# A hybrid convolution and attention block: three more channel tiles of the conv gate features computed by seven products, and the head stage shortened

**Profiler page.** One profiled execution on the slowest core, in us unless ns is written; L12 is line 12 of the kernel. 1 busy time (PEld: TensorE's weight loads), 2 busy tenths in 40 slices (PEclk: granted clock), 3 DMA queues, 4 the chain that ended last, 5 costly groups with the idle time before them and its releaser, 6 DMA issues. The chain is left out here.

```text
span 1384.3 us, 18062 instructions
## 1 busy us (share of the span) xinstructions
PE 1345.1 (97%) x6506; PEld 1177.7 (85%) x6506; DVE 854.3 (62%) x1167; ACT 526.6 (38%) x973; POOL 727.0 (53%) x487
## 2 busy tenths in 40 slices
PE   9999999989999999998998999999999999999997
PEld 8888888868888888887886888888888888888886
DVE  5566555545776867879596945545446454464547
ACT  6422322234555655655245332322323223232143
POOL 5588788521222122334584393755737547475474
PEclk9999999999999999999999999999999999999999
DMA  6221212221111111112420121212111122121113
GB/s 183 62 62 54 59 49 57 57 61 32 31 31 46 46 31 31 32 45 76 121 71 23 46 77 43 64 45 68 58 41 61 50 63 68 30 61 55 59 54 122
DMA packets 128816, 80.58 MB, mean 58 GB/s; under 512 B 8816, under 2 KB 123504, under 8 KB 128752
## 3 DMA queue, kind: packets, MB, share of 16 engines
q1 hardware_dynamic: 128752, 79.73, 19.4%
HBM read 75.53 MB, written 4.19 MB: 58 GB/s over the span
## 5 line engine op out<-in xcount | busy, mean ns | idle before, releaser
L798 POOL TENSOR_TENSOR w_lo<-raw,w_hi 128x512 fp32r<-128x512 f32 x80 | 110.4, 1380 | 204.0 <-ACT w_hi L1174 204.0
L650 POOL TENSOR_TENSOR w_lo<-raw,w_hi 128x1024 fp32r<-128x1024 f32 x28 | 69.6, 2486 | 224.8 <-ACT w_hi L857 216.2
L1631 DVE TENSOR_TENSOR res<-res,ps 128x512 f32<-128x512 f32 x128 | 87.2, 686 | 59.9 <-PE ps L1802 59.9
L1800 PE MATMUL ps<-hid_hi,wd_hi 128*128 128x512 f32 x320 | 121.5, 380 | 0.1
L1801 PE MATMUL ps<-hid_lo,wd_hi 128*128 128x512 f32 x320 | 121.3, 379 | 0.0
L1802 PE MATMUL ps<-hid_hi,wd_lo 128*128 128x512 f32 x320 | 121.3, 379 | 0.0
L2093 PE MATMUL ps<-act_hi,w_hi 128*128 128x512 f32 x320 | 121.3, 379 | 0.0
L2094 PE MATMUL ps<-act_lo,w_hi 128*128 128x512 f32 x320 | 121.3, 379 | 0.0
L2095 PE MATMUL ps<-act_hi,w_lo 128*128 128x512 f32 x320 | 121.3, 379 | 0.0
L1800 PE MATMUL ps<-act_hi,w_hi 128*128 128x512 f32 x272 | 104.5, 384 | 0.0
L1801 PE MATMUL ps<-act_lo,w_hi 128*128 128x512 f32 x272 | 103.1, 379 | 0.0
(11 more groups left out here) (248 smaller groups left out, 3608.1 us busy)
## 6 DMA issues: line engine op xcount, KB each, us to landing
raw<-in_w_in SPq DMA_DIRECT2D x28, 512.0 KB, 3.8
raw<-in_w_in SPq DMA_DIRECT2D x48, 256.0 KB, 3.1
raw<-in_w_gate SPq DMA_DIRECT2D x40, 256.0 KB, 2.9
raw<-in_w_up SPq DMA_DIRECT2D x40, 256.0 KB, 3.2
raw_d<-in_w_down SPq DMA_DIRECT2D x20, 512.0 KB, 3.4
raw<-in_w_out SPq DMA_DIRECT2D x16, 512.0 KB, 3.9
xs<-in_x SPq DMA_DIRECT2D x8, 512.0 KB, 6.8
out<-rows SPq DMA_DIRECT2D x7, 512.0 KB, 2.7
```

Of the source, the lines that this page charges most:

```text
L650: pool.tensor_tensor(w_lo[:, slot], raw[:, slot], fp(w_hi[:, slot]), ALU.subtract).then_inc(w_lo_s, 1)
L798: pool.tensor_tensor(wide(ring(w_lo, n)), src, fp(wide(ring(w_hi, n))), ALU.subtract).then_inc(pl_s, 1)
L1631: dve.tensor_tensor(tile, tile, bank, ALU.add).then_inc(add_s, 1)
L1800: pe.matmul(bank, w_h(t), hi, start=(t == 0), stop=False)
```

**Old kernel.**

| what | value |
|---|---|
| median of three runs | 1387.37 us (1385.63 to 1391.14) |
| the profiled execution's own time | 1386.09 us |
| its span in the profile | 1384.3 us |
| TensorE (PE) busy | 1345.1 us, 97% |
| VectorE (DVE) busy | 854.3 us, 62% |
| ScalarE (ACT) busy | 526.6 us, 38% |
| GpSimd (POOL) busy | 727.0 us, 53% |
| mean granted TensorE clock | 0.991 |

**Computes.**

```python
proj = jnp.einsum('bsd,de->bse', x, w_in[l])
q, k, v, cb, cc, ch, g_conv, g_attn = jnp.split(proj, SPLIT_POINTS, axis=-1)
y_conv = short_conv_mixer(cb, cc, ch, conv_w[l])
y_attn = sliding_window_attention(q, k, v, attn_sinks[l])
merged = jax.nn.sigmoid(g_conv) * y_conv + jax.nn.sigmoid(g_attn) * y_attn
mix = jnp.einsum('bse,ed->bsd', merged, w_out[l])
x = layer_norm(ALPHA * x + mix, ln1_g[l], ln1_b[l])
hid = jax.nn.silu(jnp.einsum('bsd,df->bsf', x, w_gate[l])) * jnp.einsum('bsd,df->bsf', x, w_up[l])
ffn = jnp.einsum('bsf,fd->bsd', hid, w_down[l])
x = layer_norm(ALPHA * x + ffn, ln2_g[l], ln2_b[l])
```

**Patch.** The pairs of gc with cb for the channel tiles 1, 3 and 5 move from the plain units of the head stage to the seven products of the conv stage, which now has fifteen pairs; tile 7 stays plain (PLAIN). The first three turns of the head stage then have 8 units, that is 64 steps, and their attention blocks come every 8 steps; the fourth keeps 96 steps. In the short turns the transposes stand at step 11 of their block and the value products at 15. The value rows of even turns get a buffer of their own, so that they are prepared in the turn before. ScalarE's head work no longer begins with a wait for the whole conv stage, and the order of softmax work, of the mixer's second half and of the sums of x (x_first, x_second) is set anew in the lists. The sums of x for the first token half move from the output projection to the last turn.

```diff
@@ -53,7 +53,10 @@
 COLS = {"q": COL_Q, "ga": COL_GA, "cc": COL_CC, "ch": COL_CH, "cb": COL_CB, "gc": COL_GC}
 
 
-CONV_PAIRS = [pair for k in range(NKV) for pair in (("cc", "ch", 2 * k), ("gc", "cb", 2 * k), ("cc", "ch", 2 * k + 1))]
+PLAIN = (3,)
+CONV_PAIRS = []
+for _j in range(DT):
+    CONV_PAIRS += [("cc", "ch", _j)] + ([("gc", "cb", _j)] if _j % 2 == 0 or _j // 2 not in PLAIN else [])
 NCP = len(CONV_PAIRS)
 
 
@@ -70,12 +73,12 @@
     return sum(max(conv_table(b).values()) for b in range(c)) + conv_table(c)[name]
 
 
-CONV_STEPS = conv_step(NCP - 1, "taps1")
+CONV_STEPS = conv_step(NCP - 1, "taps1" if CONV_PAIRS[-1][0] == "cc" else "hid1")
 
 
 HEAD_TILES = [(0, "q", 0), (0, "q", 1)]
 for _k in range(NKV):
-    HEAD_TILES += [(_k, "ga", 0), (_k, "ga", 1), (_k, "gc", 1), (_k, "cb", 1)]
+    HEAD_TILES += [(_k, "ga", 0), (_k, "ga", 1)] + ([(_k, "gc", 1), (_k, "cb", 1)] if _k in PLAIN else [])
     if _k < NKV - 1:
         HEAD_TILES += [(_k + 1, "q", 0), (_k + 1, "q", 1)]
 IN_TILES = PRO_TILES + len(HEAD_TILES)
@@ -84,12 +87,16 @@
 
 UNITS = [(0, 0), (0, 1), (1, 0), (1, 1)]
 for _k in range(NKV):
-    _i = 2 + 6 * _k
-    UNITS += [(_i, 0), (_i + 1, 0), (_i, 1), (_i + 1, 1), (_i + 2, 0), (_i + 2, 1), (_i + 3, 0), (_i + 3, 1)]
+    _i = HEAD_TILES.index((_k, "ga", 0))
+    UNITS += [(_i, 0), (_i + 1, 0), (_i, 1), (_i + 1, 1)]
+    if _k in PLAIN:
+        UNITS += [(_i + 2, 0), (_i + 2, 1), (_i + 3, 0), (_i + 3, 1)]
+        _i += 2
     if _k < NKV - 1:
-        UNITS += [(_i + 4, 0), (_i + 5, 0), (_i + 4, 1), (_i + 5, 1)]
+        UNITS += [(_i + 2, 0), (_i + 3, 0), (_i + 2, 1), (_i + 3, 1)]
 PRE = 4
-TURN_OF = 96
+STEP = [12 if _k in PLAIN else 8 for _k in range(NKV)]
+TURN_AT = [sum(8 * n for n in STEP[:_k]) for _k in range(NKV)]
 
 
 def kind_count(u):
@@ -105,11 +112,12 @@
     return 8 * (u + 1 - PRE)
 
 
-def block_at(b, later):
-    return TURN_OF * (b // NB) + 12 * (b % NB) + later
-
-
-LAST_TURN = TURN_OF * (NKV - 1)
+def block_at(b, later, later_of_short=None):
+    k = b // NB
+    return TURN_AT[k] + STEP[k] * (b % NB) + (later if STEP[k] == 12 else later_of_short or later)
+
+
+LAST_TURN = TURN_AT[NKV - 1]
 OUT_FROM = LAST_TURN + 64
 
 
@@ -124,8 +132,8 @@
 
 BLOCKS = range(NKV * NB)
 
-PE_STEPS = sorted([(block_at(b, 0), "scores", b) for b in BLOCKS] + [(block_at(b, 14), "turn", b) for b in BLOCKS]
-                  + [(block_at(b, 20), "values", b) for b in BLOCKS])
+PE_STEPS = sorted([(block_at(b, 0), "scores", b) for b in BLOCKS] + [(block_at(b, 14, 11), "turn", b) for b in BLOCKS]
+                  + [(block_at(b, 20, 15), "values", b) for b in BLOCKS])
 
 ACT_STEPS = scheduled(
     [(unit_end(u) + 0.1, "unit", u) for u in range(len(UNITS)) if HEAD_TILES[UNITS[u][0]][1] != "cb"],
@@ -134,37 +142,42 @@
     [(unit_end(last_unit(len(HEAD_TILES) - 2 + v)) + 0.2, "out_weight", v) for v in range(2)],
     [(out_end(v - 2) + 0.2, "out_weight", v) for v in range(2, DT)],
     [(block_at(b, 4.3), "exp", b) for b in BLOCKS],
-    [(block_at(b, 15.2), "turn", b) for b in BLOCKS],
-    [(block_at(b, 21.2), "values", b) for b in BLOCKS],
-    [(-30 if k == 0 else TURN_OF * k - 10.5, "keys", k) for k in range(NKV)],
-    [(-29 if k == 0 else TURN_OF * k + 9.5, "value_rows", k) for k in range(NKV)],
+    [(block_at(b, 15.2, 12.1), "turn", b) for b in BLOCKS],
+    [(block_at(b, 21.2, 16.1), "values", b) for b in BLOCKS],
+    [(-30 if k == 0 else block_at(NB * k - 1, 1.5), "keys", k) for k in range(NKV)],
+    [(-31 if k == 0 else TURN_AT[k] - 30.1, "value_rows", k) for k in range(NKV)],
     [(LAST_TURN + 14 + 4 * m, "mix_first", m) for m in range(6)],
     [(LAST_TURN + 63.8, "mix_first", m) for m in (6, 7)],
-    [(LAST_TURN + 94 + 1.3 * m, "mix_second", m) for m in range(6)],
+    [(LAST_TURN + 99.5 + 0.1 * m, "mix_second", m) for m in range(4)],
+    [(LAST_TURN + 105.4 + 0.1 * m, "mix_second", m) for m in (4, 5)],
     [(LAST_TURN + 112.4 + 0.1 * (m - 6), "mix_second", m) for m in (6, 7)])
 
 DVE_STEPS = scheduled(
     [(unit_end(u) + (0.2 if HEAD_TILES[UNITS[u][0]][1] == "cb" else 0.9), "unit", u) for u in range(len(UNITS))
      if HEAD_TILES[UNITS[u][0]][1] != "ga"],
     [(block_at(b, 1), "scores", b) for b in BLOCKS],
-    [(block_at(b, 8.2), "exp", b) for b in BLOCKS],
-    [(block_at(b, 16.2), "turn", b) for b in BLOCKS],
-    [(block_at(b, 22.2), "values", b) for b in BLOCKS],
-    [(-28 if k == 0 else TURN_OF * k - 7.5, "keys", k) for k in range(NKV)],
-    [(-27 if k == 0 else TURN_OF * k - 3.5, "bias", k) for k in range(NKV)],
-    [(-26 if k == 0 else TURN_OF * k + 10.2, "value_rows", k) for k in range(NKV)],
+    [(block_at(b, 8.2, 7.5), "exp", b) for b in BLOCKS],
+    [(block_at(b, 16.2, 13), "turn", b) for b in BLOCKS],
+    [(block_at(b, 22.2, 17.2), "values", b) for b in BLOCKS],
+    [(-28 if k == 0 else block_at(NB * k - 1, 4.5), "keys", k) for k in range(NKV)],
+    [(-27 if k == 0 else block_at(NB * k - 1, 8.5, 7.7), "bias", k) for k in range(NKV)],
+    [(-29 if k == 0 else TURN_AT[k] - 29.2, "value_rows", k) for k in range(NKV)],
     [(LAST_TURN + 14.8 + 4 * m, "mix_first", m) for m in range(6)],
     [(LAST_TURN + 64.6, "mix_first", m) for m in (6, 7)],
+    [(LAST_TURN + 25.5 + 6 * m, "x_first", m) for m in range(6)],
+    [(LAST_TURN + 114.5 + 0.1 * (m - 6), "x_first", m) for m in (6, 7)],
     [(out_end(v) + 0.3, "out_sum", v) for v in range(DT)],
-    [(LAST_TURN + 95 + 1.3 * m, "mix_second", m) for m in range(6)],
-    [(LAST_TURN + 113.2 + 0.1 * (m - 6), "mix_second", m) for m in (6, 7)])
+    [(LAST_TURN + 101 + 0.1 * m, "mix_second", m) for m in range(2)],
+    [(LAST_TURN + 107 + 0.1 * m, "mix_second", m) for m in range(2, 6)],
+    [(LAST_TURN + 113.2 + 0.1 * (m - 6), "mix_second", m) for m in (6, 7)],
+    [(LAST_TURN + 115 + 1.6 * m, "x_second", m) for m in range(DT)])
 
 POOL_STEPS = scheduled(
     [(-39, "weight", 0), (-32, "weight", 1)],
     [(unit_end(last_unit(t - 2)) + 1.5, "weight", t) for t in range(2, len(HEAD_TILES))],
     [(unit_end(last_unit(len(HEAD_TILES) - 2 + v)) + 1.5, "out_weight", v) for v in range(2)],
-    [(TURN_OF * k + 61, "merge_first", k) for k in range(NKV)],
-    [(TURN_OF * k + 110, "merge_second", k) for k in range(NKV)],
+    [(block_at(NB * k + 3, 25, 20), "merge_first", k) for k in range(NKV)],
+    [(block_at(NB * k + 7, 25.5, 20.5), "merge_second", k) for k in range(NKV)],
     [(out_end(v - 2) + 1.5, "out_weight", v) for v in range(2, DT)],
     [(out_end(m) + 2, "channel_sum", m) for m in range(6)])
 
@@ -253,7 +266,8 @@
             o_lo = sb(st, "o_lo", [HD, G * P])
             sb(st, "to_keys_too", [P, 120])
             sb(st, "under_keys", [P, 2 * S + NKV * NB * HD])
-            sb(st, "under_m_lo", [P, DT, HALF])
+            vs_even = sb(st, "vs_even", [P, NB, 2 * HD], F32R)
+            sb(st, "under_m_lo", [P, DT * HALF - NB * 2 * HD])
             q_st = sb(st, "q_st", [P, G, S], F32R)
             ks_hi = sb(st, "ks_hi", [P, S], F32R)
             ks_lo = sb(st, "ks_lo", [P, S], F32R)
@@ -314,6 +328,9 @@
 
         ps = ctx.enter_context(nc.psum_tensor("ps", [P, 8, HALF], F32))
         SCORE, TURN, OUT = 3, 5, 7
+
+        def value_rows(k):
+            return vs if k % 2 else vs_even
 
         prob = exps[:, 0:G * 2 * P].rearrange("p (g k) -> p g k", g=G)
 
...
@@ -951,10 +969,8 @@
 
             def head_weight(t):
 
-                if t == 0:
-                    free, count = c_prod, 7 * (NCP - 1) + 5
-                elif t == 1:
-                    free, count = c_prod, 7 * NCP
+                if t < 2:
+                    free, count = c_prod, max(n + 1 for n in range(7 * NCP) if n % 4 // 2 == t)
                 else:
                     free, count = unit_s, 2 * PRO_TILES + last_unit(t - 2) + 1
                 high_part(16 * ((PRO_TILES + t) // 2 + 1), t % 2, free, count)
...
@@ -1000,11 +1016,11 @@
                     act.activation(ks_hi[to * HD:(to + 1) * HD], kst[rows, k // 2], ACT.Copy).then_inc(prep_act, 1)
 
             def value_rows_high(k):
-                if k:
-                    act.wait_ge(values_s, NB * k)
-                else:
-                    act.wait_ge(v_kept, 8)
-                act.activation(vs[:, :, 0:HD], vst[:, k].rearrange("p (b d) -> p b d", b=NB),
+                if k == 0:
+                    act.wait_ge(c_prod, 7 * NCP)
+                if k > 1:
+                    act.wait_ge(values_s, NB * (k - 1))
+                act.activation(value_rows(k)[:, :, 0:HD], vst[:, k].rearrange("p (b d) -> p b d", b=NB),
                                ACT.Copy).then_inc(prep_act, 1)
 
             def probs_high(b):
@@ -1055,7 +1071,6 @@
                 act.wait_ge(out_s, out_slot_free(v))
                 act.activation(out_hi(v), raw[:, v % 2], ACT.Copy).then_inc(w_hi_s, 1)
 
-            act.wait_ge(c_pair, CONV_STEPS)
             for step, n in ACT_STEPS:
                 if step == "unit":
                     head_unit(n)
...
@@ -1432,7 +1448,7 @@
```

(43 more changed lines are left out.)

**After the run.** Run time went up by 1.6%.

The kernel became slower: 1409.5 us, median of four runs, against 1387.3 us before; the ratio is 1.016 with a 95% interval of 1.013 to 1.019. The profiled execution spans 1406.7 us, 22.4 more than before.

A forecast was written before the change was run, and what follows sets the result against it. TensorE was taken to set the pace, with VectorE setting the short turns. Gains of 7.7 + 6 + 2 + 2 for clock, minus 6, gave about 12 us less: 1375.5 us, range 1365 to 1387.

The forecast's parts named there:

- Matmuls removed: Conv stage: seven products take 84 matmuls a pair, plain units 96; three moved pairs remove 36 matmuls, 7.7 us.
- Head stage start: End of the conv stage: ScalarE's weight copy no longer waits for the last taps, worth 2 of 4.8 us.
- Output projection: Its start, sums of x moved to last turn: 6 of the 6.8 us pt_lo wait back, plus 2 for clock.
- The short turns: Head stage: VectorE sets them, 66 to 67 us each; stalls 12 to 14 us against 7.4 before, costing about 6 us.
- The gate work that leaves VectorE: Head stage, short turns: VectorE loses only the conv gate work, about 3 us a turn.
- The other side: Short turns: VectorE's order makes every block 9.2 us instead of 7.8, turn 74 us, kernel 1396 us; chance of slower 0.09.

**Why the prediction was wrong.**

The prediction said 1375.5 us and the kernel took 1409.5. Main cause: in the three short turns of the head stage TensorE came to the value product before VectorE had written pt_lo, in 17 blocks, 39.6 us of waiting, which also left its clock at the lower level behind the longest ones (pt_lo is the low part of the transposed probabilities, the last thing that the value product needs). With the value products three steps later, and the pieces of ScalarE, VectorE and GpSimd that follow them moved along, the work was unchanged and the kernel took 1370.2 us, 39 us less; that wait was 3.5 us.

Point by point:

- Matmuls removed. I said that seven products for three more pairs save 36 matmuls, 7.7 us. That held: the page counts 36 fewer, and the conv stage stayed at 187 matmuls in 40 us. GpSimd and ScalarE kept up, as forecast.
- Head stage start. I gave 2 of 4.8 us for ScalarE's weight copy no longer waiting for the last taps. The wait fell to 1.3 us, and the first scores came 3.9 us earlier than the three added pairs (53.9 us) explain. The forecast was a little low.
- Output projection. I forecast 8 us from moving the sums of x to the last turn, clock included; from turn 3 to the end the kernel took 8.5 us less. With all four turns left plain the same stretch gained 10.9 us. Both are counted from VectorE's first scores of turn 3; from TensorE's they are 12.3 and 10.8 us. The size came out near the forecast partly by luck. The wait of 6.8 us for pt_lo that I named is gone, but a new one of 4.6 us stands in the output projection, about as long as the wait of 4.8 us for GpSimd's channel sum that went away; I had forecast neither.
- The short turns. This is the step that failed: "VectorE sets the short turns: I estimate 66 to 67 us each". I took VectorE's busy sum, about 60 us against 62 us of matmuls, and added a few microseconds. They took 80 to 81 us with VectorE busy 175.6 of 240.2 us, 73%. The stalls that I put at 12 to 14 us in all measured 39.6, and at most 14 us more went to the lower clock. My sum has the stage 61.6 - 6 = 55.6 us shorter, and it was 19.0 (counted to VectorE's first scores of turn 3): 36.6 us of error, against which the other parts came out 2 to 3 us better, so 34 us in all. (The gate work that leaves VectorE was 4.0 us a turn, 187.5 - 175.6 over three, where I had 3.) A busy sum says whether the work can fit, and here it was even right: with the value products three steps later the first two turns took 67.2 and 66.6 us, and TensorE's waits in the stage came to 7.5 + 3.5 = 11 us, near the 12 to 14 I had given for the stalls. What it does not say is whether each result is there when TensorE's fixed order asks for it. I never followed one block of the short schedule from its transposes to its value product. In the kernel after that is four steps, eight matmuls or 1.7 us in a unit of the first token half, while ScalarE's copy takes 1.09 us, pt_lo 1.28, and up to 5.2 us of VectorE's list (query low part 1.41, scores 1.23, minimum 1.23, attention sums 1.3) stand ahead of pt_lo.
- The other side. I had named it: VectorE's order makes every short block late, 9.2 us each, a turn of 74 us, 1396 us, with a chance of 0.09. The mechanism was the real one and its size too small. The blocks were not all late: those with the gate's units took about 8 us, the four with the next turn's queries and keys 11.8, 12.7, 10.6 and 13.4 us in turn 1. A block in which ScalarE's and VectorE's query work precedes the softmax closes a ring with TensorE: unit, ScalarE's rounded copy of it (q_st), query low part, scores, pt_lo, value product, next unit. Its length, and not any engine's sum, was the block's period; this is read from the timeline of one such block (12.7 us from scores to scores), and two runs bear it out. With the value products later, the first three of these four blocks took 8.8, 8.9 and 8.0 us. With only the query's low part put behind pt_lo they took 10.1, 9.4 and 8.1 us, and the kernel 1395.3 us; that this is the 1396 us of the other side is chance.

The change's other parts were worth keeping: with all four turns plain, and the second value buffer, the freed weight copy and the new lists kept, the kernel took 1373.0 us. The seven products for three more pairs brought 2.8 us more of their 7.7 when the value products stood later (1370.2 us; the two intervals overlap, so this difference is not resolved). The stage was then 36.7 us shorter than in the kernel after, and how this splits between waiting and clock is only partly known: about 28 us are waits (39.6 against 11 us), and the stage's mean granted clock of 0.94 against 0.98 bounds the rest at 14 against 4 us.

**What to carry to other kernels.**

When a software-pipelined stage is shortened, check for each result the distance in its consumer's order between the instruction that starts it and the one that needs it, in matmuls actually issued there and not in schedule steps (here four steps were 8 matmuls, 1.7 us), and set it against everything that stands ahead of it in the producer's list. A sum of busy time is only a lower bound for a stage: here a ring through three in-order engines set the period while VectorE was 73% busy. Moving the consumer later by three steps cost nothing here and took the kernel from 1409.5 to 1370.2 us; such a move should be tried before a shorter stage is given up.

**What the runs showed of the hardware.**

In the kernel after, each wait of nearly 5 us on TensorE was followed by a stretch at the lower clock (granted 0.55 as a mean from 430 to 437 us), so long waits cost more than their length. Of the shorter ones most were not, but three of the four waits of 2.8 us in the head stage were. Two of the same length, ended at 404.75 and at 567.15, and what came behind them:

```profile
405.60:409.00 3.40, 3.40 (x10) 2.68 (x9) 1.41 (x1) 0.00 (x0) 0.33 (x1) 0.50 0.00 0
...
567.20:577.00 9.80, 9.61 (x51) 8.28 (x51) 7.26 (x10) 4.13 (x11) 1.14 (x1) 1.00 0.00 0
```

The length of a wait alone does not tell whether the clock falls.

VectorE's small bias pass took 3.46 us for four instructions (from 488.54) in the kernel with the value products later, where the kernel before needed 1.43. The first of the four took 2.45 us, the others 0.41 each. GpSimd's timeline of that moment:

```profile
487.52 3.19 POOL L667 TENSOR_TENSOR w_lo<-raw,w_hi 128x1024 fp32r<-128x1024 f32 x1 [5.95 <-ACT w_hi L875]
```

GpSimd's weight pass ended at 490.71, and VectorE's long instruction at 490.99. The weight pass itself, begun while VectorE still worked on exps (until 488.50), took 3.19 us in place of 2.4. The scores pass, which reads PSUM, kept its 1.2 us beside GpSimd (479.61, beside a weight pass from 479.20). The Trainium skill (SBUF — State Buffer, Terms) says that VectorE and GpSimd share a port pair of SBUF that one holds for a whole instruction while the other is blocked; the trace fits this, though no run here varied it.
